# A decoder layer's stages ahead of the MLP rewritten: x turned against a diagonal of its norms, half of the k-tiles in plain fp32, attention ahead of retention

### What does this kernel compute?

```python
mod = silu(c) @ w_ada + b_ada                       # 2048 -> 6 x 2048
shift1, scale1, gate1, shift2, scale2, gate2 = split(mod, 6)
h = rms_norm(x, norm1_g) * (1 + scale1) + shift1    # x: 512 x 2048
rq, rk, rv, rg, dq, dk, dv, iq, ik, iw = split(h @ w_in)
# retention, 8 heads of 128: xpos-rotated rq, rk, decay gamma_h, layer norm, gate
y_ret = silu(rg) * layer_norm(retention(rot(rq), rot(rk) * 128**-0.5, rv)) * ret_beta
# sparse attention, 8 heads on 2 key heads; 16 index heads of 64 pick 128 keys
score = sum_h relu(iq_h @ rms(ik).T) * iw_h         # causal, then top 128
y_dsa = softmax(rms(dq) * 128**-0.5 @ rms(dk).T, on the picked keys) @ dv * dsa_beta
x = x + gate1 * (concat(y_ret, y_dsa) @ w_out)
h = rms_norm(x, norm2_g) * (1 + scale2) + shift2
out = x + gate2 * (square(relu(h @ w_mlp1)) @ w_mlp2)
```

### Which lines change?

- Start: x arrives by token rows, its squares are summed by ACT, and PE multiplies each block with a diagonal matrix of the inverse norms, which turns and scales it at once; GpSimd keeps only the small powers.
- The gains of the modulation come out of the ada reduction itself, by its factor and first value.
- The keys of retention are made in two halves of k (A1, then A2 and B2), the first four values beside the second; their rotation is on DVE.
- Attention comes ahead of retention; queries are taken in the order iq, dq, rq, rg. The probabilities are scaled before they are turned. The decay mask is put together from a factor per key and one per row, so no masks are loaded; x_own is the core's own block of x and stays.
- In C1 to C4 and WO every odd unit (but for the first two of C1) is not split: PE multiplies it as plain fp32 with unsplit activations.
- More ada chunks lie in C4, WO and M1 and fewer in B; a plan of slots replaces the fixed turn of the ring.

```diff
+A1_KT = KT // 2
+B1_W, B4_W = 384, 272
+RUNS = (("A1", 0, 8, 1, 1024), ("A2", 0, 2, 1, 1024), ("A3", 0, 2, 2, 512), ("A2", 2, 2, 1, 1024), ("A3", 2, 2, 2, 512),
+        ("A2", 4, 4, 1, 1024), ("B1", 0, 8, 2, B1_W), ("B2", 0, 4, 2, 512), ("B3", 0, 8, 2, 512), ("B4", 0, 8, 2, B4_W),
+        ("C1", 0, 16, 1, 1024), ("C2", 0, 16, 1, 1024), ("C3", 0, 16, 1, 1024), ("C4", 0, 16, 1, 1024),
+        ("WO", 0, 32, 1, 1024), ("M1", 0, 128, 1, 1024), ("M2", 0, 64, 1, 1024))
...
+def is_plain(u):
+    name, i = UNITS[u][0:2]
+    return name in ("C1", "C2", "C3", "C4", "WO") and i % 2 == 1 and (name != "C1" or i > 3)
+SPLITS = [u_ for u_ in range(U_END) if not is_plain(u_)]
+HI_N = {u_: n_ for n_, u_ in enumerate(SPLITS)}
+SPLIT = 4
...
+W_AT_KT = {0: 0, 1: 2, 3: 4, 5: 6, 7: 8, 9: 10, 10: 12, 11: 14, 12: 16, 14: 18}
...
-ADA_BETWEEN = {"B1": (3, 3, 2, 3), "B2": (3, 3, 3, 3), "B3": (3, 3, 3, 3), "B4": (2, 2, 2, 2),
-               "C1": (1, 0, 1, 1, 0, 1, 1, 0), "C2": (0, 0, 1, 0, 0, 1, 0, 0), "C3": (0, 1, 0, 0, 0, 1, 0, 0),
-               "C4": (0, 1, 0, 0, 0, 1, 0, 0), "WO": (0, 1, 0, 0, 1, 0, 0) + (0,) * 9}
...
+ADA_BESIDE = {"B1": (2, 2, 2, 2), "B2": (3, 3), "B3": (3, 2, 3, 2), "B4": (2, 1, 1, 2),
+              "C1": (0, 1, 1, 0, 1, 1, 1, 0), "C2": (1, 0, 1, 0, 0, 0, 0, 0), "C3": (0, 0, 0, 0, 0, 0, 1, 1),
+              "C4": (0, 1, 1, 0, 1, 0, 1, 1), "WO": (0, 1, 1, 1, 0, 1, 0, 1, 1, 0, 1, 1, 0, 1, 0, 0), "M1": (1, 1, 1)}
...
+    plan, held = [], [None] * RING
+    for n, item in enumerate(STREAM):
+        slot = min(range(RING), key=lambda s: (-1, s) if held[s] is None else (done[STREAM[held[s]]], s))
+        old = held[slot]
+        plan.append((slot, old, 1 + (plan[old][2] if old is not None else 0)))
+        held[slot] = n
...
-TOPK_END = TOPK_AT + TOPK // 4
-RQ_TURN_AT = U_C3 + 2
-RET_AT = U_C3 + 4
-GATE_AT = RET_AT + 2 * HEADS + 3
-YR_TURN_AT = GATE_AT + 2
-DQ_TURN_AT = U_WO
-LOGITS_AT = [U_WO + 2 + 8 * hd_ // 7 for hd_ in range(HEADS)]
+TOPK_END = TOPK_AT + TOPK // 8
...
+LOGITS_AT = [U_C3 + 14 + 2 * hd_ for hd_ in range(HEADS)]
 TURNS_AT = [u_ + 2 for u_ in LOGITS_AT]
-OUTS_AT = [u_ + 3 for u_ in LOGITS_AT]
-YD_AT = OUTS_AT[-1] + 1
-G1_AT = YD_AT + 2
+PV_AT = [TURNS_AT[3] + 1, TURNS_AT[7] + 1]
+YD_AT = [u_ + 1 for u_ in PV_AT]
+RQ_ROTATE_AT = (U_C4, U_C4 + 2)
+RQ_TURN_AT = (U_C4 + 3, U_C4 + 5)
...
+INNER_AT = [U_C4 + 14 + 2 * p_ for p_ in range(HEADS // 2)]
+O_AT = [u_ + 2 for u_ in INNER_AT]
...
+def lag(u):
+    return 2 if U_C1 <= u < U_M1 else 4
...
-                if item == ("w", U_B4):
-                    sp.dma_start(piece_more[:], masks_in[:, PIECES - DECAY:, :]).then_inc(neg_landed, 16)
-                if item == ("w", U_C2 + 8):
+                    sp.dma_start(rot_all[:], tables[:, P:P + 2 * L].rearrange("p (a n) -> p a n", a=2)).then_inc(rot_landed, 16)
+                    sp.dma_start(rotq[:], rot_own).then_inc(rot_landed, 16)
+                if item == ("w", U_C2 + 2):
...
-                if item == ("w", U_C2 + 8):
+                    sp.dma_start(rot_all[:], tables[:, P:P + 2 * L].rearrange("p (a n) -> p a n", a=2)).then_inc(rot_landed, 16)
+                    sp.dma_start(rotq[:], rot_own).then_inc(rot_landed, 16)
...
-                if item == ("w", U_WO + 12):
-                    sp.wait_ge(inner_ready, HEADS)
-                    sp.dma_start(piece[:, X_OWN:X_OWN + 4, :], x_own).then_inc(xo_landed, 16)
...
+            for b in range(1, NB):
+                square_x(b)
+            act.wait_ge(rstd1_ready, 1)
+            for b in range(NB):
+                copy(diag[:, b, :], ident[:], diag_ready, scale=ms_x[:, b:b + 1])
+            for kt in range(KT):
+                act.wait_ge(xn_turned, kt + 1)
+                copy(x_in[:, :, LO, kt, :], blocks(bank[:, kt % 8, :]), xn_copied)
+            for kt in range(KT):
+                if kt in W_AT_KT:
+                    split_hi(W_AT_KT[kt])
+                    split_hi(W_AT_KT[kt] + 1)
+                if kt == A1_KT:
+                    serve(U_A2 - 1)
+                h_high(kt)
...
             pool.wait_ge(half_set, 1)
-            root(ms_x[:], ms_x[:], NB, ms1_ready, 1, rstd1_ready)
-            pool.wait_ge(rstd1_taken, 1)
-            for kt in range(KT):
-                pool.tensor_tensor(x_in[:, :, LO, kt, :], x_in[:, :, LO, kt, :], blocks(rstd1[:]), ALU.mult).then_inc(xn_ready, 1)
-            pool.wait_ge(const_landed, 64)
-            for j in range(4):
-                pool.wait_ge(rk_taken, 2 * j + 2)
-                rotate(pool, own, rkT[:, 2 * j, :], rkT[:, 2 * j + 1, :], rot_all[:, 0, :], rot_all[:, 1, :],
-                       scr[:, 0, :], scr[:, 1, :], rk_rotated, j + 1)
-            root(ms_k[:], ms_k[:], 3 * NB, kms_ready, 1, krstd_ready)
-            root(ms_r[:, 0:4], ms_r[:, 0:4], 4, rms_ready, 1, rrstd_ready)
-            for i in range(2):
-                pool.wait_ge(gate_e_ready, i + 1)
-                pool.tensor_tensor(gate[i], gate[i], gate_e[i], ALU.mult).then_inc(gate_ready, 1)
-            root(ms_r[:, 4:8], ms_r[:, 4:8], 4, rms_ready, 2, rrstd_ready)
-            root(ms_q[:], ms_q[:], HEADS, qms_ready, 1, qrstd_ready)
-            root(ss2[:, 4:5], ss2[:, 4:5], 1, ms2_ready, 1, rstd2_ready)
+            root(ms_x[:], NB, ms1_ready, 1, rstd1_ready)
+            root(ms_k[:], 3 * NB, kms_ready, 1, krstd_ready)
+            root(ms_q[:], HEADS, qms_ready, 1, qrstd_ready)
+            root(ms_r[:, 0:4], 4, rms_ready, 1, rrstd_ready)
+            root(ms_r[:, 4:8], 4, rms_ready, 2, rrstd_ready)
+            root(ss2[:, 4:5], 1, ms2_ready, 1, rstd2_ready)
...
+                pair = not is_plain(u + 1)
+                at_ = HI_N[u] % SPLIT
+                dve.wait_ge(hi_done, HI_N[u] + (2 if pair else 1))
+                if not pair:
+                    out_, in_, high = w_lo[:, slot_, 0:width], raw[:, slot_, 0:width], w_hi[:, at_, 0:width].bitcast(F32)
...
+                dve.tensor_tensor_reduce(raw[:, slot_, :], raw[:, slot_, :], c_rows[:], factor, first, ALU.mult, ALU.add,
+                                         mod[:, col:col + 1]).then_inc(ada_read, 1)
...
+                if u in ROTATE_AT:
+                    j = ROTATE_AT.index(u)
+                    if j < 2:
+                        dve.wait_ge(rk_taken, 4)
+                        dve.wait_ge(rot_landed, 32)
+                    else:
+                        dve.wait_ge(rk_whole, 4)
+                    rotate(dve, own, rkT[:, 2 * j, :], rkT[:, 2 * j + 1, :], rot_all[:, 0, :], rot_all[:, 1, :],
+                           scr[:, 0, :], scr[:, 1, :], rk_rotated, j + 1)
...
+                if u == U_B3 - 1:
+                    dve.wait_ge(used, U_B3)
+                    dve.wait_ge(rk_part, 4)
+                    for f in range(4):
+                        dve.scalar_tensor_tensor(rkT[:, 4 + f, :], bank[:, 4 + f, :], float(P) ** -0.5, rkT[:, 4 + f, :],
+                                                 ALU.mult, ALU.add).then_inc(rk_whole, 1)
...
+                    own.link(dve.reciprocal(sums[:, hd:hd + 1], sums[:, hd:hd + 1]))
+                    dve.tensor_scalar(prob[hd % 2], prob[hd % 2], sums[:, hd:hd + 1], None, ALU.mult).then_inc(p_ready, 1)
...
+            def plain(u):
+                name, i = UNITS[u][0:2]
+                landed(pe, CHUNK_OF[u])
+                if name == "WO":
+                    k, part = wo_place(i)
+                    pe.wait_ge(yd_plain if k < HEADS else yr_plain, k % HEADS // 2 + 1)
+                    x, banks = (yd_t if k < HEADS else yr_t)[:, k % HEADS // 2, :], (MAIN, ALT)[part]
+                else:
+                    pe.wait_ge(h32_ready, 1)
+                    x, banks = h_own32[:, i // 2, :], MAIN if name in ("C1", "C3") else ALT
+                slot_, first = unit_cols(u)
+                for n, b in enumerate(banks):
+                    last = pe.matmul(bank[:, b, :], x, raw[:, slot_, first + 512 * n:first + 512 * n + 512], start=False, stop=False)
+                last.then_inc(used, 1)
...
+            for kt in range(KT):
+                need(pe, xn_copied, kt - 7)
+                if kt < 4:
+                    pe.wait_ge(c_ready, kt + 1)
+                for b in range(NB):
+                    if kt == 0:
+                        pe.wait_ge(diag_ready, b + 1)
+                        pe.wait_ge(x_landed[b], 16)
+                    last = pe.matmul(bank[:, kt % 8, P * b:P * b + P], x_block(b)[:, P * kt:P * kt + P], diag[:, b, :],
...
+            for u in range(0, U_B1):
+                main(u, HI)
+                main(u, LO)
+            for u in range(U_B1, U_END, 2):
                 main(u, HI)
                 slot(u)
-                main(u + 1, HI)
-                main(u, LO)
-                main(u + 1, LO)
+                if is_plain(u + 1):
+                    plain(u + 1)
+                    main(u, LO)
+                else:
+                    main(u + 1, HI)
+                    main(u, LO)
+                    main(u + 1, LO)
```

(151 more changed lines are left out.)

795 lines of the change are left out of this document (384 added, 411 removed).

### Where does the old version spend its time?

How to read it: one execution, slowest core, us unless ns; L and a number is a source line. 1 busy time by engine, 2 the same in 40 slices (tenths; PEclk the granted TensorE clock), 3 DMA queues, 4 the chain that set the end, 5 groups by cost and what they waited for, 6 DMA issues and landing times. The chain is left out here.

```text
span 932.9 us, 9051 instructions; the slowest of 8 cores (925.5 to 932.9 us)
## 1 busy us (share of the span) xinstructions
PE 771.3 (83%) x3432; PEld 612.2 (66%) x3432; DVE 729.0 (78%) x641; ACT 451.6 (48%) x590; POOL 119.9 (13%) x52
## 2 busy tenths in 40 slices
PE   2358688897999976698698678997999999999996
PEld 2246566675887765355587556766777777778775
DVE  4688778698976677779988965587788888888776
ACT  5222322412112123466333455767777877777663
POOL 0770000299800000000000110000000000000000
PEclk7578979999899989989897979998999999999999
DMA  8977999889899999999763783695999999999994
GB/s 267 346 252 245 330 310 329 276 250 345 284 300 339 346 342 335 342 346 343 253 241 123 258 274 139 226 287 185 318 345 347 343 332 343 343 334 338 347 343 144
DMA packets 40316, 274.95 MB, mean 295 GB/s; under 512 B 4304, under 2 KB 4688, under 8 KB 8272
## 3 DMA queue, kind: packets, MB, share of 16 engines
q1 hardware_dynamic: 40272, 274.36, 86.8%
HBM read 273.82 MB, written 0.52 MB: 294 GB/s over the span
## 5 line engine op out<-in xcount | busy, mean ns | idle before, releaser
L575 DVE TENSOR_TENSOR w_lo<-raw,w_hi 128x2048 fp32r<-128x2048 f32 (+2 forms) x168 | 380.6, 2279 | 156.2 <-ACT w_hi L337 153.5
L337 ACT ACTIVATE w_hi<-raw 128x1024 fp32r<-128x1024 f32 (+2 forms) x336 | 335.1, 1041 | 285.3 <-DMA raw<-stream 200.7
L582 DVE CUSTOM_DVE_ANT_0 raw<-raw,c_rows 128x2048 f32<-128x2048 f32 x88 | 220.0, 2519 | 10.0 <-DMA raw<-stream 9.9
L813 PE MATMUL bank<-w_hi,h 128*128 128x512 f32 (+2 forms) x640 | 159.3, 400 | 25.6 <-ACT w_hi L337 25.6
L813 PEld LDWEIGHTS bank<-w_hi,h 128*128 128x128 f32 x640 | 117.8, 205 | 58.6 <-ACT w_hi L337 33.0
L813 PE MATMUL bank<-h,w_hi 128*128 128x512 f32 x352 | 95.9, 436 | 47.2 <-ACT w_hi L337 46.4
L813 PEld LDWEIGHTS bank<-h,w_hi 128*128 128x128 f32 x352 | 74.4, 215 | 68.2 <-issue 50.1
L813 PE MATMUL bank<-w_hi,h_hi_t 128*128 128x512 f32 x256 | 100.5, 392 | 0.5 <-issue 0.5
L813 PE MATMUL bank<-w_hi,h_lo_t 128*128 128x512 f32 x256 | 99.7, 389 | 0.0
L816 PE MATMUL bank<-w_lo,h 128*128 128x512 f32 (+1 forms) x320 | 77.9, 385 | 11.7 <-DVE w_lo L575 11.7
L816 PEld LDWEIGHTS bank<-w_lo,h 128*128 128x128 f32 x320 | 57.6, 196 | 27.6 <-DVE w_lo L575 17.3
(11 more groups left out here) (151 smaller groups left out, 747.6 us busy)
## 6 DMA issues: line engine op xcount, KB each, us to landing
raw<-stream SPq DMA_DIRECT2D x248, 1024.0 KB, 13.9
x_in<-x_all SPq DMA_DIRECT2D x4, 1024.0 KB, 11.9
raw<-stream SPq DMA_DIRECT2D x4, 768.0 KB, 13.1
raw<-stream SPq DMA_DIRECT2D x4, 544.0 KB, 17.7
piece<-masks_in SPq DMA_DIRECT2D x1, 1536.0 KB, 23.1
piece<-x_own SPq DMA_DIRECT2D x1, 1024.0 KB, 10.0
piece_more<-masks_in SPq DMA_DIRECT2D x1, 768.0 KB, 14.1
rot_all<-tables SPq DMA_DIRECT2D x1, 512.0 KB, 8.1
```

What stands on the lines that cost most here:

```text
L337: act.activation(dst, src, ACT.Copy, **kw).then_inc(done, 1)
L575: dve.tensor_tensor(out_, in_, high, ALU.subtract).then_inc(lo_done, 1)
L582: dve.tensor_tensor_reduce(raw[:, n % RING, :], raw[:, n % RING, :], c_rows[:], 1.0, 0.0, ALU.mult, ALU.add, mod[:, ADA_COLS[i]:ADA_COLS[i ...
L813: last = pe.matmul(dst, a, b, start=start and n == 0, stop=False)
```

### How long did it take before?

| | before |
|---|---|
| time, median of 3 | 967.44 us |
| span of the profiled execution, slowest core | 932.9 us (its own time was not recorded) |
| cores' spans | 925.5 to 932.9 us |
| PE, DVE, ACT, GpSimd (POOL) busy | 83%, 78%, 48%, 13% |
| DMA: share of 16 engines, of the queue with the stream | 86.8% |

### What happened to the run time?

Change in run time: -5.8%.

The changed kernel takes 912.2 us (median, 910.4 to 912.6 but for one execution at 931.7) against 964.7 us of the kernel before on the same chip: ratio 0.9424, 95% interval 0.934 to 0.951. The medians are of all executions, while the ratios leave out the slow ones, in which some cores show a lower granted clock, so a ratio is not exactly the quotient of its two medians. The profiled execution took 912.6 us, its longest span is 910.8 us (core 2). In the executions whose spans are listed the time is 1.7 to 2.0 us above the longest span, but for one with 3.4 us; the profiled execution of the kernel before, with a span of 932.9 us, was therefore quicker (about 935 us) than the ones timed beside it (961 to 975 us).

A forecast was written before the change was run, and what follows sets the result against it. The prediction took the weight stream to bound the kernel, with 131 us of the span below its full rate. Gains of 50, 18 and 9 us made 77 us, from 967 to 890 us, 8 in 10 between 850 and 932.

The forecast's parts named there:

- 50 us from C1 to WO: 443 to 676 us: short in-order waits of retention, top-k and attention lose 76 us; spreading work returns two thirds, 50.
- 18 us in the early part: First twelve slices, losing 40 us: GpSimd's scaling of x and rotation leave the path, under half returns, 18 us.
- 9 us of traffic: Whole stream: masks and x_own are not loaded late, 3 MB less traffic, 9 us.
- its rival: Top-k every unit, attention scaling, PE limit: C and WO still wait, later ada chunks delay MLP; 985 us, slower 0.06.
- The weight stream bounds the kernel: Whole kernel: 274.95 MB at about 343 GB/s makes 802 of the 932.9 us span traffic that must flow.
- Plain fp32 costs PE at most 3.8 us a pair: Plain units' stretch: 3.8 us against 3.06 us per 1 MB chunk; mostly hides, a quarter of chunks being ada, skipped by PE.

The follow-up runs named there:

- h zero: Activations h set to zero at their source: in the changed kernel 899.3 us, ratio 0.9488; in the kernel before 941.5 us, ratio 0.9971.

### Why was the prediction right, and where its steps were wrong?

The forecast was 890 us with a range of 850 to 932, from 967 us; measured were 912.2 us, ratio 0.942, and 0.960 on another chip. Sign and range held. The gain of 77 us that it worked out came to 52 us by the medians on the first chip and to some 38 us by the ratio on the other. The range held in part by luck: of the three terms that it was added up from (50 us from C1 to WO, 18 us in the early part, 9 us of traffic) the first came out as nothing, the second as 37 us out of other causes, and the MLP grew by 6.5 us that the sum had not.

Stage B4 is the last one over all tokens, C1 to WO are the projections of the core's own rows and the output product, and ada chunks are the 1 MB pieces of the modulation's weights, which only DVE reads.

**The main cause.** The largest single gain is that half of the units from C1 to WO are multiplied as plain fp32, so that ACT needn't copy them nor DVE subtract: 27 us. By differences between kernels, each the mean of eight cores of one profiled execution, the mean span fell by 30 us (929.1 to 899.3 us):

- Plain fp32: 27 us gained. Put alone into the kernel before, it shortened C1 to WO from 265.6 to 238.3 us, and the whole to a ratio of 0.973 (0.952 to 0.994). With it taken out of the changed kernel, and the small work served four units behind the split as before, that stretch took 296.5 instead of 263.6 us on the same chip.
- The new order of the small work from C1 to WO and what came with it: 14 us lost (238.3 to 252.0 us at equal plain units and equal ada chunks).
- The first values of retention's keys made beside the others in two halves, and the new start: 18 us gained by the end of B4 (363.4 to 344.9 us, ada chunks in their old places). With them 480 instead of 384 products of 512 columns, counted from the code, are done by the end of stage A, at 175 to 180 us at full clock, where the kernel before had ended it at 182. At 0.229 us a product (218 in 50 us) the 96 more are 22 us of PE's work, an estimate that fits. The start itself wasn't quicker: the first product with h began at 46 to 48 us, before at 42 to 44 us. The parts were not tested one by one.
- 13 ada chunks moved out of B: 18 us gained there (344.9 to 326.7; 24 us against the other chip's 320.8), 14 lost from C1 to WO (12 there), 5 in the MLP. In sum that is 1 us lost or 7 us gained, by the execution it is compared with: no gain is shown.

The parts rest on single profiled executions on three chips, whose cores differ by 5 us and more, so the first two are clear of that noise and the sum of the last is not.

**The weight stream bounds the kernel, 343 GB/s where nothing stalls.** Right for the MLP and for B at full clock, where 320 to 347 GB/s are sustained. The Trainium skill, "HBM Reference", section "Specifications (TRN2)", gives about 358 GB/s as the share of a core. The best slices, 345 to 347 GB/s, agree with it.

**Short in-order waits from C1 to WO; spreading them returns 50 of 76 us.** This step failed. The waits were there, but with the new order the stretch was 14 us longer. What shortened it was less work for DVE and ACT per pair of units, which the prediction had listed beside the spreading. And the stretch had been given ten more ada chunks, 12 to 14 us, which the prediction put under its rival only. So it took 266.0 us after 265.6. In the changed kernel the 30 us with the top-k rounds have DVE nearly full and the stream at a share of 0.40. Core 4 (stretch; busy us and instructions of PE, its weight loads, DVE, ACT, GpSimd; granted clock, DMA share, GB/s):

```profile
400.00:430.00 30.00, 25.00 (x80) 13.87 (x80) 27.90 (x46) 7.42 (x9) 2.54 (x1) 1.00 0.40 136
```

and the probabilities' copy waits 30.5 us for their turn from C1 to WO (engine, line waited for: us, times, longest):

```profile
ACT pT L412 <- PE bank L941: 30.5, 8, 5.5
```

That a round of top-k in every unit and the scaling ahead of the turn are what costs the 14 us is read from these rows only; neither was tried alone.

**Plain fp32 costs PE at most 3.8 us a pair, and mostly hides.** Right: PE's busy time in the stretch was 219 us without and 215 us with plain units (core 4). Of the chunks in the stretch 23 of 71 are ada after the change, a third and not the quarter that it took; that leaves PE more room, not less.

**In the early part GpSimd's work leaves the path: 18 of 40 us.** The size was too small and the cause not the one named. B4 ended 37 us earlier in the mean. With the rotation put back on GpSimd it ended at the same time within 2 us. Without GpSimd's scaling of x the first product began 4 us later, not earlier. The two halves of the keys, with the start, gave 18 us and the moved ada chunks 18 us. The prediction took neither into its sum. That moving chunks helps B follows from the rates that it had before it (284 to 346 GB/s in most slices of B, 139 to 287 in WO), but the stretches behind B paid as much: from C1 to WO DVE, which reads them, was busy 185 instead of 162 us (core 4).

**Masks and x_own: 9 us.** The traffic fell by 3.1 MB as said; its time wasn't measured by itself.

**What it had not in view: the third clock level.** With PE full from 110 us on, the granted clock of the changed kernel falls to 0.81, in one execution for about 90 us on four cores and, with breaks, to 410 us and later on the other four. In one execution of the changed kernel a core that was spared ended B4 at 310.6 and all at 877.8 us, and one that was at 0.81 from 113 us to about 253 us ended them at 325.4 and 895.3 us. With h zero, when the level was gone ahead of the MLP, B4 ended at 313.8 us in the mean, against 326.7 and 320.8 us. So it costs about 10 us by the end of B4, an estimate from these ends. The times alone don't show it: the ratio with h zero, 0.949, lies between the two of the changed kernel, 0.942 and 0.960. The Trainium skill, "TensorE: Matmul & The Clock Gate", section "Seeing it yourself", describes a peak-current limiter that grants a whole die 13/16 of the clock once three of its cores run dense matmuls, and says that all-zero operands don't trip it. The level, and its absence with zeros, agree with that. That a whole die has it together does not: in one execution cores 2 and 3 never had it while 0 and 1 did, and the MLP, as dense, ran at 1.0; here the measurement decides.

### What carries over to other kernels?

When a stretch is held by a chain through several engines in a fixed order, look first for work that can be left undone by the busiest two, even at a higher price on a third with room: plain fp32 products on PE gained 27 us where they replaced a copy and half a subtraction. Holes in the stream are not enough of a reason to put traffic there: ask also what its reader has to do. Thirteen chunks moved out of a stretch that the stream bound freed 18 to 24 us there, and the same chunks, read by DVE, cost 17 to 19 us in the stretches that took them in. And test a reordering apart from a saving that comes with it: here the saving hid that the new order had lost 14 us.

### What did the runs show of the hardware?

- A granted clock of 0.81 as a third level beside 0.5 and 1. In the changed kernel it came in stretches of 40 us and of 90 us and longer, on pairs of neighbouring cores together (core 0 with 1, 2 with 3, and so on) and at different times for the pairs: in one execution 2 and 3 never had it, 6 and 7 from 113 us, 0 and 1 from 249 us to 393 us.
- The changed instructions aren't what brings it. The kernel before with plain units alone does the same work as the kernel before up to the end of B4, and its eight cores had 0.81 for most of 120 to 230 us in one execution. In that order PE wasn't full and the low level cost at most a few us: B4 ended at 366.9 us in the mean, before at 363.4 and, on another chip with h zero, at 365.8 us. Core 4 of the kernel before, then with plain units alone:

```profile
150.00:200.00 50.00, 45.18 (x183) 36.36 (x184) 39.32 (x33) 14.58 (x22) 18.89 (x8) 0.93 0.84 267
150.00:200.00 50.00, 46.96 (x168) 38.01 (x168) 37.23 (x32) 13.94 (x21) 18.02 (x9) 0.77 0.82 261
```

- Dense work alone didn't bring it: the MLP, with PE busy 217.6 of 233 us, ran 290 us at 1.0 in the profiled executions of the kernel before and of the changed one. In other kernels a pair had it for 160 us there (h zero: 603 to 762 us; plain units alone: 620 to 780 us).
- With the activations all zero and the weights as they are, it did not occur in the first 600 us on any core of the profiled execution, though the instructions of these stages were the same; with real data all eight had it in one execution and six in another.
